# First block's output projection: five of eight weight units as seven-product units, with the spreads of their inputs on VectorE

## The chip, the cores and the metric

One core of one Trainium2 chip runs the whole program; the time is device microseconds of one launch. Three runs of the kernel before gave a median of 2053.35 us (2051.73 to 2053.61).

## The reference, cut to what matters

Three blocks follow one another on 256 tokens of width 1024, all in float32. The first block, around its end:

```python
y_ret = o_ret * jax.nn.silu(g_ret)            # 1024 features
y_lru = o_lru * jax.nn.silu(g_lru)            # 1024 features
mixed = jnp.concatenate([y_ret, y_lru], axis=-1)
h = h + jnp.einsum('bte,ed->btd', mixed, w_out)   # w_out: 2048 x 1024
return rms_norm(h, norm_out_g)
```

The second block starts with projections of that norm (q, k, v and five smaller ones), an attention over eight heads with a relative bias, and a feed-forward network. The third block has an RWKV layer, a gMLP layer, cross attention and four feed-forward networks.

## The kernel before, in words

**Weights.** All weights come from HBM in one stream of units of 1 MB (128 partitions x 2048 floats), which SyncE loads in their order of use into a ring of six slots (L2913). A slot is refilled as soon as TensorE has finished the unit in it, so the load of unit n is issued when unit n - 6 is done. The first block's units are 0 to 31: 0 to 15 for x_lru, q, k and v, 16 to 23 for the two gates (`gate_unit`, eight of them), and 24 to 31 for the output projection.

**Plain units.** In a projection unit (`p_unit`, L249 and L252; `first_unit`, L271) the unit gives 256 output features from all 1024 inputs. In a "d" unit (`d_unit`, L311) it is 256 input features by all 1024 outputs; eight of them add up in PSUM banks 4 to 7, and the last one closes these banks one after the other.

**Seven-product units.** Most units of the kernel run in another form (`fast_products`, L612). A pair of input blocks by a pair of output blocks by two halves of the tokens is a 2x2 by 2x2 block product. It is made with seven block products instead of eight. This needs sums of weight blocks, which GpSimd makes with four TENSOR_TENSORs of 128x512 for each unit (`prepare_weights`, L573, L575, L576 and L578), three of them into a "prep tile" and one in place in the ring. It needs spreads of the inputs too, made by VectorE (`spread_input`), and a combination of the seven results: ScalarE copies the first product out of PSUM (`copy_first`, L683), and VectorE makes four small additions from PSUM (`fast_sum`, L729, L733, L735 and L737). Every such unit has a number z; TensorE waits with it until `fw_ready` is 4z + 4, that is for GpSimd's fourth instruction. In the first block ten units (q, k, v; z = 0 to 9) have this form, with two prep tiles in turn.

**The first block's end.** TensorE goes through score and output products of the retention heads, mixed with the gate units, and then through the eight d units. Of these the first four read y_ret (`W[0]`, semaphore `b1_y`), the other four read y_lru (`W[7]`, `b1_y_lru`). VectorE computes both just before (L1182, L1198). As each PSUM bank is closed, `add_residual` (L479) adds it to h, multiplies by the gain (L425) and adds squares (L418); TensorE begins the next block's first unit (`first_unit`, L271) feature block by feature block, and then multiplies the squares (L393).

**GpSimd's queue, in order.** (1) The ten units of `b1_fast`. (2) One DMA that writes the bias rows of the second block's attention to HBM (L2958): the source is 8 partitions of 384 floats, each repeated 128 times. (3) A wait until that DMA has landed. (4) A wait for the last use of the decay table, then two DMAs that read those rows back, skewed, into the same table (L2964, L2965). (5) A wait for the block's h, then the load of `mem` (L2968). (6) Later `prepare_weights` of the second block's feed-forward network.

```python
pool.wait_ge(S["b2_bias_read"], 1)
pool.dma_start(bias_rows..., c.relg[0:8, :]....to_broadcast([8, P, 384])).then_inc(S["bias_loaded"], 16)
pool.wait_ge(S["bias_loaded"], 16)
pool.wait_ge(S["b1_prob"], 8)
```

Of the kernel before, what the change touches and what calls it, by code (L numbers as in the profile page):

```python
# [16 lines left out]
ALU = mybir.AluOpType  # L17
# [3 lines left out]
P = 128  # L21
# [469 lines left out]


FAST = ["b2_ffn", "l0_ffn1", "l0_ffn2", "l1_ffn1", "l1_ffn2"]
FAST_ORDER = ["b1_fast", "b2_ffn", "l0_ffn1", "l0_x", "l0_ffn2", "l1_ffn1", "gm", "l1_x", "l1_ffn2"]
PREPS = 3


def fast_counts():

    unit_of, first_out, out = [], {}, 0  # L500
    first_unit_of = {}
    for name in FAST_ORDER:
        if name == "b1_fast":
            start, units, outs = PLAN["b1_q"][0] + 2, 10, 10
        elif name == "gm":
            start, units, outs = PLAN["gm_v"][0], 22, 18
        elif name in ("l0_x", "l1_x"):
            start, units, outs = PLAN[name + "q"][0] + 2, 6, 6
        else:
            start, units, outs = PLAN[name][0] + 2, 3 * FFI - 2, 2 * (FFI - 1) + 4  # L510
        first_unit_of[name], first_out[name] = len(unit_of), out
        unit_of += range(start, start + units)
        out += outs
    return unit_of, first_unit_of, first_out
# [17 lines left out]
    return 2 if z < FAST_Z["b2_ffn"] else PREPS  # L532


def early_tile(c, z):

    if z % 2:
        flat = c.work[4][:, :, :].rearrange("p a b -> p (a b)")[:, 0:1536]
    else:
        flat = c.table[:, :, :].rearrange("p a b -> p (a b)")[:, 1536:3072]  # L540
    return flat.rearrange("p (s k n) -> p s k n", s=3, k=4)
# [247 lines left out]
def fast_residual(c, dve, name, f, scale, gain, ch):  # L789

    S, r = c.S, RESID.index(name)
    if name == "gm_out":
        g = FAST_G["gm"] + 14
    elif f is None:
        g = FAST_G[name[:-1]] + 2
    else:
        g = FAST_G[name] + 2 * (FFI - 1)

    def complete(b):
        if f is None and name != "gm_out":  # L800
# [42 lines left out]
def b1_scalar(c, act):  # L843
# [68 lines left out]
    for p in range(5):  # L912
# [9 lines left out]
        if p < 4:  # L922
# [5 lines left out]
    rms_scalar(c, act, NK["b1_out"], 0)  # L928


def b1_tensor(c, pe):
# [100 lines left out]
    gate_unit(7, lambda: means(3))  # L1032
    variances(3)
    n0, _ = PLAN["b1_out"]
    for u in range(8):
        pe.wait_ge(S["b1_y"] if u < 4 else S["b1_y_lru"], u % 4 + 1)
        src = W[0] if u < 4 else W[7]
        d_unit(c, pe, n0 + u, lambda k: src[:, 2 * (u % 4) + k, :], u == 0, u == 7,
               before_fourth=(lambda: pe.wait_ge(S["b1_var_read"], 4)) if u == 0 else None)


def b1_vector(c, dve, ch):
# [158 lines left out]
    for p in range(5):  # L1201
# [20 lines left out]
        if p == 3:  # L1222
            lru_out(0)
            lru_out(1)
    lru_out(2)
    lru_out(3)
    add_residual(c, dve, "b1_out", PLAN["b1_out"][0] + 7, 1.0, lambda b: ("norm_out_g", b))
    rms_vector(c, dve, "b1_out", c.h)


# [95 lines left out]

def b2_tensor(c, pe):
    S, nc, V, mm = c.S, c.nc, b2_views(c), c.nc.tensor.matmul
    norm_units(c, pe, "b2_q", "b1_out")

    pe.wait_ge(S["rstd_ready"], NK["b1_out"] + 1)
    for name in ("b2_k", "b2_v"):
        n0, q0 = PLAN[name]
        for u in range(2):
            p_unit(c, pe, n0 + u, q0 + u, c.h, token_major=name == "b2_v")
        if name == "b2_k":
            rms_tensor(c, pe, NK["mem"])
# [1552 lines left out]
def build(nc, x, params, consts, late_consts, stream, decay, gates, rel_bias, w_pool, bias_rows, mem, lora1,  # L2890
          lora_wa, lora_g, spatial, spatial_b, out):
    with ExitStack() as ctx:
# [57 lines left out]
        def _(pool):  # L2950
# [2 lines left out]

            pool.wait_ge(S["b1_conv"], 6)
            prepare_weights(c, pool, "b1_fast")

            pool.wait_ge(S["b2_bias_read"], 1)
            pool.dma_start(bias_rows.rearrange("h p y -> h p y"),  # L2958
# [5 lines left out]
            pool.dma_start(c.table[:, :, P:384], skewed(flat, 127, T)).then_inc(S["bias_loaded"], 16)  # L2964
            pool.dma_start(c.table[:, :, 0:P], skewed(flat, 127 + P, P)).then_inc(S["bias_loaded"], 16)  # L2965

            pool.wait_ge(S["h_ready"], HR["b1_out"])
            pool.dma_start(c.work[7][:, :, :], mem).then_inc(S["late_loaded"], 16)  # L2968

# [121 lines left out]
```

## Time and profile before

| | us |
|---|---|
| median of 3 runs | 2053.35 |
| the profiled execution, its own time | 2053.31 |
| its span, first to last instruction | 2051.5 |
| TensorE busy (matmul) | 2017.8 (98% of the span) |
| VectorE busy | 1162.4 (57%) |
| GpSimd busy | 1071.3 (52%) |
| ScalarE busy | 377.3 (18%) |
| mean granted TensorE clock | 0.993 of full speed |

A float32 matmul has two records in the trace, so a count of 256 is 128 matmuls. L numbers are lines of the kernel before. Of the time outside the span there are 1.8 us.

### The profile page before, as it was taken

The page shows a single profiled execution, that of the slowest core. Times are in us where ns is not written, and L with a number is a line of the kernel's source. Part 1 is how long each engine was busy: PE and PEld are TensorE (multiplying, and loading weights), DVE is VectorE, ACT ScalarE, POOL GpSimd, SP SyncE. Part 2 cuts the span into 40 slices and gives each one's busy share as a digit, 9 for nine tenths or more (in the row PEclk, how much of TensorE's full clock was granted, in tenths as well). Part 3 has the DMA queues.
Part 4 walks back from the last instruction along what each step waited for, and adds up shares of the span by engine and source line. Part 5 has one row for each costly group of instructions (what it writes and reads, how often), then busy time and mean ns, then how long its engine had stood idle before and what let it go on. Part 6 is the DMA issues. An engine that isn't in the chain of part 4 may idle for free.

```text
span 2051.5 us, 39961 instructions
## 1 busy us (share of the span) xinstructions
PE 2017.8 (98%) x17174; PEld 1906.2 (93%) x17174; DVE 1162.4 (57%) x2002; ACT 377.3 (18%) x787; POOL 1071.3 (52%) x815
## 2 busy tenths in 40 slices
PE   8999999999999999999999999999999999999998
PEld 7998887899998999978788999999999999999998
DVE  6866134456516774436757577726772455576752
ACT  1352022133202000023421210001000231120000
POOL 1820000368853888300001568885888677547884
PEclk9999999999999999999999999999999999999999
DMA  8463443344443444523002344444444544434441
GB/s 313 149 187 138 164 162 114 125 165 168 175 173 123 165 167 172 180 103 123 24 4 103 116 155 173 175 165 164 165 165 166 204 163 147 151 115 167 171 175 64
DMA packets 44025, 307.67 MB, mean 150 GB/s; under 512 B 5304, under 2 KB 5560, under 8 KB 8016
## 3 DMA queue, kind: packets, MB, share of 16 engines
q1 hardware_dynamic: 40752, 291.78, 39.6%
q0 software_dynamic: 2096, 7.31, 1.3%
q10 hardware_dynamic: 1008, 6.10, 0.8%
q8 instruction: 135, 2.21, 0.4%
q14 instruction: 34, 0.28, 0.1%
HBM read 302.54 MB, written 2.62 MB: 149 GB/s over the span
## 4 chain that ended last, share of the span: by engine, by line
PE 91%; DVE 6%; issue 1%; ACT 1%; DMA 0%; DVEq 0%; SPq 0%; ACTq 0%
PE ps L612 60%; PE ps L252 13%; PE ps L311 5%; PE ps L249 2%; PE ps L271 1%; PE ps L286 1%; DVE sb_work L425 1%; PE ps L1730 1%; DVE sb_xn L2667 1%; DVE sb_work L418 1%; PE ps L1755 1%; PE ps L393 0%; DVE sb_h L813 0%; DMA sb_ring<-stream 0%; PE ps L2425 0%
## 5 line engine op out<-in xcount | busy, mean ns | idle before, releaser
L612 PE MATMUL ps<-sb_work,sb_ring 128*128 128x128 f32 x4064 | 487.9, 275 | 0.3 <-DVE sb_work L2049 0.3
L612 PEld LDWEIGHTS ps<-sb_work,sb_ring 128*128 128x128 f32 x4064 | 470.6, 192 | 1.0 <-issue 0.5
L573 POOL TENSOR_TENSOR sb_table<-sb_ring 128x512 f32<-128x512 f32 x131 | 168.2, 1284 | 420.2 <-PE ps L612 196.3
L612 PE MATMUL ps<-sb_work,sb_table 128*128 128x128 f32 x2304 | 291.8, 275 | 0.0
L612 PEld LDWEIGHTS ps<-sb_work,sb_table 128*128 128x128 f32 x2304 | 274.2, 192 | 0.0
L576 POOL TENSOR_TENSOR sb_ring<-sb_ring 128x512 f32<-128x512 f32 x199 | 274.1, 1377 | 0.0
L575 POOL TENSOR_TENSOR sb_table<-sb_table,sb_ring 128x512 f32<-128x512 f32 x131 | 183.9, 1404 | 10.3
L612 PE MATMUL ps<-sb_xn,sb_ring 128*128 128x128 f32 x1536 | 187.3, 275 | 0.0
L612 PEld LDWEIGHTS ps<-sb_xn,sb_ring 128*128 128x128 f32 x1536 | 180.1, 192 | 0.6
L578 POOL TENSOR_TENSOR sb_table<-sb_ring,sb_table 128x512 f32<-128x512 f32 x131 | 175.8, 1342 | 0.0
L573 POOL TENSOR_TENSOR sb_pad<-sb_ring 128x512 f32<-128x512 f32 x63 | 80.6, 1280 | 158.8 <-PE ps L612 111.0
L252 PE MATMUL ps<-sb_work,sb_ring 128*128 128x256 f32 x736 | 162.8, 380 | 0.0
L252 PEld LDWEIGHTS ps<-sb_work,sb_ring 128*128 128x128 f32 x736 | 139.4, 190 | 20.5 <-issue 1.7
L612 PE MATMUL ps<-sb_work,sb_pad 128*128 128x128 f32 x1144 | 144.2, 275 | 0.0
L612 PEld LDWEIGHTS ps<-sb_work,sb_pad 128*128 128x128 f32 x1144 | 135.9, 192 | 0.0
L729 DVE TENSOR_TENSOR sb_t<-ps,sb_std 128x256 f32<-128x256 f32 x75 | 31.3, 417 | 148.1 <-ACT sb_std L683 148.1
L311 PE MATMUL ps<-sb_work,sb_ring 128*128 128x256 f32 x480 | 104.3, 379 | 0.8 <-DVE sb_work L2819 0.8
L311 PEld LDWEIGHTS ps<-sb_work,sb_ring 128*128 128x128 f32 x480 | 91.0, 190 | 14.1 <-DVE sb_work L2819 1.2
L683 ACT ACTIVATE sb_std<-ps 128x128 f32<-128x128 f32 x80 | 22.1, 276 | 417.7 <-PE ps L612 417.7
L575 POOL TENSOR_TENSOR sb_pad<-sb_pad,sb_ring 128x512 f32<-128x512 f32 x63 | 87.1, 1382 | 5.0
L733 DVE TENSOR_TENSOR sb_t<-ps,sb_t 128x256 f32<-128x256 f32 x100 | 42.5, 425 | 82.3 <-PE ps L612 80.5
L729 DVE TENSOR_TENSOR sb_t<-ps,sb_rstd 128x256 f32<-128x256 f32 x25 | 10.5, 422 | 138.6 <-ACT sb_rstd L683 138.6
(454 smaller groups left out, 3113.0 us busy)
## 6 DMA issues: line engine op xcount, KB each, us to landing
sb_ring<-stream SPq DMA_DIRECT2D x275, 1024.0 KB, 4.8
sb_table<-decay ACTq DMA_DIRECT2D x2, 768.0 KB, 21.0
bias_rows<-sb_relg POOLq DMA_DIRECT2D x1, 1536.0 KB, 35.2
sb_con<-consts ACTq DMA_DIRECT2D x1, 1216.0 KB, 9.6
sb_table<-lora POOLq DMA_DIRECT2D x1, 1152.0 KB, 6.0
sb_h<-x SPq DMA_DIRECT2D x2, 512.0 KB, 6.6
sb_ring<-stream SPq DMA_DIRECT2D x2, 512.0 KB, 8.6
sb_work<-gates ACTq DMA_DIRECT2D x1, 1024.0 KB, 14.1
```

Of the source, the lines that this page charges most:

```text
L249: mm = c.nc.tensor.matmul(out[:, m, :], x[:, k, m * P:m * P + P], w[:, k, :], start=k == 0, stop=k == KB - 1)
L252: mm = c.nc.tensor.matmul(out[:, m, :], w[:, k, m * P:m * P + P], x[:, k, :], start=k == 0, stop=k == KB - 1)
L271: mm = c.nc.tensor.matmul(c.bank(q)[:, m * T:m * T + T], w[:, k, m * P:m * P + P], x[:, k, :], start=k == 0 and m == 0, stop=k == KB - 1, ...
L311: mm = c.nc.tensor.matmul(c.ps[:, 4 + m // 2, (m % 2) * T:(m % 2) * T + T], w[:, k, m * P:m * P + P], x2(k), start=first and k == 0 and m ...
L573: v.tensor_tensor(s[:, 0], a[1][0], a[1][1], ALU.add).then_inc(S["fw_ready"], 1)
L575: v.tensor_tensor(s[:, 1], s[:, 0], a[0][0], ALU.subtract).then_inc(S["fw_ready"], 1)
L576: v.tensor_tensor(a[1][0], a[0][0], a[1][0], ALU.subtract).then_inc(S["fw_ready"], 1)
L578: v.tensor_tensor(s[:, 2], a[0][1], s[:, 1], ALU.subtract).then_inc(S["fw_ready"], 1)
L612: ins = mm(fast_bank(c, g, b)[:, i * P:i * P + P], *(sides[::-1] if token_major else sides), start=first and i == 0 and j == 0, stop=last ...
L683: c.nc.scalar.activation(first_product(c, g), fast_bank(c, g, 0)[:, 0:P], ACT.Copy).then_inc(c.S["fast_p1"], 1)
L729: ch.step(v.tensor_tensor(out.rearrange("p (a t) -> p a t", a=4)[:, 0:4:3, :], two[:, P:3 * P].rearrange("p (a t) -> p a t", a=2), p1, ALU ...
L733: ch.step(v.tensor_tensor(out[:, P:3 * P].rearrange("p (a t) -> p a t", a=2), two[:, 4 * P:6 * P].rearrange("p (a t) -> p a t", a=2), u2, ...
```

## The change

The weights of the last five d units are stored in the seven-product form. They are cut by output features: the ten remaining input blocks make five pairs, four groups of 256 outputs make four "parts", and the 20 (part, pair) pieces fill five units of four pieces each. TensorE does three plain units into banks 4 to 7, then the five others into banks 0 to 3, two banks for a part in turn. VectorE spreads the five pairs of y (three TENSOR_TENSORs each), adds banks 4 to 7 to h (four of 128x512), and closes each part with `fast_sum`. ScalarE copies four first products. GpSimd prepares the first of the five units ahead of the DMA that writes the bias rows, and the other four behind the two DMAs that read them back. The five units have z = 10 to 14, in two prep tiles in turn; GpSimd waits with unit z until unit z - 2 is done.

```diff
@@ GpSimd @@
             pool.wait_ge(S["b1_conv"], 6)
             prepare_weights(c, pool, "b1_fast")
+            pool.wait_ge(S["b1_m_ready"], 8)
+            prepare_weights(c, pool, "b1_out", slice(0, 1))
 
             pool.wait_ge(S["b2_bias_read"], 1)
             pool.dma_start(bias_rows.rearrange("h p y -> h p y"),
...
             pool.dma_start(c.table[:, :, 0:P], skewed(flat, 127 + P, P)).then_inc(S["bias_loaded"], 16)
 
+            prepare_weights(c, pool, "b1_out", slice(1, None))
             pool.wait_ge(S["h_ready"], HR["b1_out"])
             pool.dma_start(c.work[7][:, :, :], mem).then_inc(S["late_loaded"], 16)
@@ TensorE @@
-    for u in range(8):
-        pe.wait_ge(S["b1_y"] if u < 4 else S["b1_y_lru"], u % 4 + 1)
-        src = W[0] if u < 4 else W[7]
-        d_unit(c, pe, n0 + u, lambda k: src[:, 2 * (u % 4) + k, :], u == 0, u == 7,
+    for u in range(OUT_PLAIN):
+        pe.wait_ge(S["b1_y"], u + 1)
+        d_unit(c, pe, n0 + u, lambda k: W[0][:, 2 * u + k, :], u == 0, False,
                before_fourth=(lambda: pe.wait_ge(S["b1_var_read"], 4)) if u == 0 else None)
+    z0, g = FAST_Z["b1_out"], FAST_G["b1_out"]
+    pe.wait_ge(S["b1_y"], 4)
+    pe.wait_ge(S["b1_y_lru"], OUT_PLAIN)
...
+    for u in range(OUT_PAIRS):
+        pe.wait_ge(S["fw_ready"], 4 * (z0 + u) + 4)
+        at = 4 * u
+        while at < 4 * u + 4:
+            part = at // OUT_PAIRS
+            pairs = range(at, min(4 * u + 4, OUT_PAIRS * part + OUT_PAIRS))
+            if at % OUT_PAIRS == 0 and part > 1:
+                pe.wait_ge(S["fast_read"], g - 1)
+            if u == 1 and part == 0:
+                pe.wait_ge(S["b1_y_lru"], 4)
+            end = pairs[-1] % OUT_PAIRS == OUT_PAIRS - 1
+            ins = fast_products(c, pe, n0 + OUT_PLAIN + u, z0 + u, pairs,
...
+                                at % OUT_PAIRS == 0, end, spread_of(pairs[-1]) if part == 0 else None)
+            if end and part < 3:
+                ins.then_inc(S["bank_complete"], 1)
...
@@ second block, TensorE @@
+    pe.wait_ge(S["fast_read"], FAST_G["b1_out"] + 3)
     norm_units(c, pe, "b2_q", "b1_out")
     pe.wait_ge(S["rstd_ready"], NK["b1_out"] + 1)
+    pe.wait_ge(S["fast_read"], FAST_G["b1_out"] + 4)
@@ VectorE @@
+    def spread_out(k):
+        p = k + OUT_PLAIN
+        dve.wait_ge(S["b1_y" if p < 4 else "b1_y_lru"], p % 4 + 1)
+        y4, yt4 = (x.rearrange("p (a t) -> p a t", a=4) for x in (out_pair(c, k), out_spread(c, k)))
+        v.tensor_tensor(yt4[:, 0:2, :], y4[:, 1:4:2, :], y4[:, 0:2, :], ALU.subtract).then_inc(S["b1_spread"], 1)
+        dve.wait_ge(S["b1_spread"], 4 + 3 * k + 1)
+        v.tensor_tensor(yt4[:, 2, :], y4[:, 3, :], yt4[:, 0, :], ALU.subtract).then_inc(S["b1_spread"], 1)
+        dve.wait_ge(S["b1_spread"], 4 + 3 * k + 2)
+        v.tensor_tensor(yt4[:, 3, :], y4[:, 2, :], yt4[:, 2, :], ALU.subtract).then_inc(S["b1_spread"], 1)
     lru_out(2)
     lru_out(3)
-    add_residual(c, dve, "b1_out", PLAN["b1_out"][0] + 7, 1.0, lambda b: ("norm_out_g", b))
+    for k in range(OUT_PAIRS):
+        spread_out(k)
+    c.wait_done(dve, PLAN["b1_out"][0] + OUT_PLAIN - 1)
+    for b in range(4):
+        h = c.h[:, 2 * b:2 * b + 2, :]
+        ch.step(v.tensor_tensor(h, h, c.ps[:, 4 + b, :].rearrange("p (m t) -> p m t", m=2), ALU.add))
+    fast_residual(c, dve, "b1_out", None, 1.0, lambda b: ("norm_out_g", b), ch)
@@ prep tiles @@
 def early_tile(c, z):
-    if z % 2:
+    if z >= FAST_Z["b1_out"]:
+        flat = c.work[1 if z % 2 else 8][:, :, :].rearrange("p a b -> p (a b)")[:, 0:1536]
+    elif z % 2:
```

## Rows read from the trace of the kernel before

**Rows 1.** the page: busy time of the engines over the span

```profile
PE 2017.8 (98%) x17174; PEld 1906.2 (93%) x17174; DVE 1162.4 (57%) x2002; ACT 377.3 (18%) x787; POOL 1071.3 (52%) x815
```

**Rows 2.** TensorE in order of time, 195.6 to 300 (start us, us, what)

```profile
196.37 55.42 PE L311 MATMUL ps<-sb_work,sb_ring 128*128 128x256 f32 x256
251.62 7.07 PE L271 MATMUL ps<-sb_work,sb_ring 128*128 128x256 f32 x32
258.52 1.03 PE L393 MATMUL ps<-sb_work,sb_con 128*128 128x256 f32 x4
```

**Rows 3.** GpSimd in order of time, 100 to 260

```profile
105.79 1.72 POOL L578 TENSOR_TENSOR sb_table<-sb_ring,sb_table 128x512 f32<-128x512 f32 x1
108.11 1.31 POOL L573 TENSOR_TENSOR sb_work<-sb_ring 128x512 f32<-128x512 f32 x1 [0.60 <-PE ps L612]
...
112.08 1.44 POOL L578 TENSOR_TENSOR sb_work<-sb_ring,sb_work 128x512 f32<-128x512 f32 x1
113.47 1.10 POOL L2958 DMA_DIRECT2D bias_rows<-sb_relg  x1
185.78 0.92 POOL L2964 DMA_DIRECT2D sb_table<-bias_rows  x1 [71.20 <-DVE sb_hid L1210]
...
253.00 0.56 POOL L2968 DMA_DIRECT2D sb_work<-mem  x1 [65.42 <-DVE sb_h L479]
```

**Rows 4.** TensorE in order of time: one seven-product unit, next one's start

```profile
60.42 1.95 PE L612 MATMUL ps<-sb_xn,sb_ring 128*128 128x128 f32 x16
...
66.67 0.50 PE L612 MATMUL ps<-sb_xn,sb_ring 128*128 128x128 f32 x3
```

**Rows 5.** SyncE's load of unit 27, and its time to landing (last number)

```profile
175.52 0.33 SPq L2913 DMA_DIRECT2D sb_ring<-stream  x1
...
sb_ring<-stream SPq DMA_DIRECT2D x1, 1024.0 KB, 4.8
```

**Rows 6.** the page, DMA issues: the write of the bias rows, us to landing

```profile
bias_rows<-sb_relg POOLq DMA_DIRECT2D x1, 1536.0 KB, 35.2
```

**Rows 7.** GpSimd in order of time, 380 to 387: a preparation beside an idle VectorE

```profile
381.05 1.26 POOL L573 TENSOR_TENSOR sb_table<-sb_ring 128x512 f32<-128x512 f32 x1 [61.07 <-DMA sb_ring<-stream]
...
384.86 1.27 POOL L578 TENSOR_TENSOR sb_table<-sb_ring,sb_table 128x512 f32<-128x512 f32 x1
```

**Rows 8.** DMA queues in the stretch 128 to 132: packets, MB, share of 16 engines

```profile
q0 software_dynamic: 43, 0.20, 47.2%
q1 hardware_dynamic: 8, 0.05, 2.9%
```

**Rows 9.** DMA issues, 180 to 200: one read of the bias rows, us to landing

```profile
sb_table<-bias_rows POOLq DMA_DIRECT2D x1, 1024.0 KB, 7.9
```

**Rows 10.** TensorE in order of time and its granted clock (third number), 861 to 866

```profile
862.33 15.74 PE L286 MATMUL ps<-sb_work,sb_ring 128*128 128x256 f32 x64 [1.59 <-DVE sb_work L2640]
...
865.00:866.00 1.00, 1.00 (x4) 0.62 0.64 230
```

**Rows 11.** TensorE's busy time and granted clock in stretches of 2 us

```profile
980.00:982.00 2.00, 0.00 (x0) 0.95 0.00 0
982.00:984.00 2.00, 1.77 (x7) 0.50 0.00 0
...
988.00:990.00 2.00, 2.00 (x66) 0.84 0.00 0
```

**Rows 12.** DMA issues, 112 to 116: a ring load beside the write, us to landing

```profile
sb_ring<-stream SPq DMA_DIRECT2D x1, 1024.0 KB, 24.7
```

**Rows 13.** VectorE in order of time, 182 to 247

```profile
184.19 1.01 DVE L1210 TENSOR_TENSOR sb_hid<-ps,sb_table 128x384 f32<-128x384 f32 x2
...
246.64 0.69 DVE L479 SCALAR_TENSOR_TENSOR sb_h<-ps,sb_h 128x512 f32<-128x512 f32 x1 [41.26 <-PE ps L311]
```

**Rows 14.** TensorE after a seven-product residual: first unit and norm, 1380 to 1400

```profile
1391.56 7.07 PE L271 MATMUL ps<-sb_work,sb_ring 128*128 128x256 f32 x32
1398.85 1.13 PE L393 MATMUL ps<-sb_work,sb_con 128*128 128x256 f32 x4 [0.21 <-DVE sb_work L418]
```

More of the change, by code:

```diff
@@ L493 @@
 FAST = ["b2_ffn", "l0_ffn1", "l0_ffn2", "l1_ffn1", "l1_ffn2"]
-FAST_ORDER = ["b1_fast", "b2_ffn", "l0_ffn1", "l0_x", "l0_ffn2", "l1_ffn1", "gm", "l1_x", "l1_ffn2"]
+FAST_ORDER = ["b1_fast", "b1_out", "b2_ffn", "l0_ffn1", "l0_x", "l0_ffn2", "l1_ffn1", "gm", "l1_x", "l1_ffn2"]
 PREPS = 3
+OUT_PAIRS = 5
+OUT_PLAIN = 8 - OUT_PAIRS
 def fast_counts():
@@ L504, in fast_counts @@
             start, units, outs = PLAN["b1_q"][0] + 2, 10, 10
+        elif name == "b1_out":
+            start, units, outs = PLAN[name][0] + OUT_PLAIN, OUT_PAIRS, 4
         elif name == "gm":
@@ L532, in tiles, with out_pair, out_spread @@
     return 2 if z < FAST_Z["b2_ffn"] else PREPS
+def out_pair(c, k):
+    p = k + OUT_PLAIN
+    return c.work[0 if p < 4 else 7][:, 2 * (p % 4):2 * (p % 4) + 2, :].rearrange("p j t -> p (j t)")
+def out_spread(c, k):
+    p = k + OUT_PLAIN
+    return c.work[3 if p < 4 else 4][:, 2 * (p % 4):2 * (p % 4) + 2, :].rearrange("p j t -> p (j t)")
 def early_tile(c, z):
-    if z % 2:
+    if z >= FAST_Z["b1_out"]:
+        flat = c.work[1 if z % 2 else 8][:, :, :].rearrange("p a b -> p (a b)")[:, 0:1536]
+    elif z % 2:
         flat = c.work[4][:, :, :].rearrange("p a b -> p (a b)")[:, 0:1536]
@@ L793, in fast_residual @@
         g = FAST_G["gm"] + 14
+    elif name == "b1_out":
+        g = FAST_G[name]
     elif f is None:
@@ L799, in complete @@
     def complete(b):
-        if f is None and name != "gm_out":
+        if name == "b1_out":
+            if b < 3:
+                dve.wait_ge(S["bank_complete"], 3 * DPROJ.index(name) + b + 1)
+            else:
+                c.wait_done(dve, PLAN[name][0] + 7)
+        elif f is None and name != "gm_out":
             c.wait_done(dve, PLAN[name][0] + b)
@@ L927, in b1_scalar @@
                                  ACT.Square).then_inc(S["b1_cen_sq"], 1)
-    rms_scalar(c, act, NK["b1_out"], 0)
+    for b in range(4):
+        copy_first(c, act, FAST_G["b1_out"] + b)
+        act.wait_ge(S["h_ready"], b + 1)
+        squares(c, NK["b1_out"], b, c.h)
+    rms_root(c, act, NK["b1_out"])
 def b1_tensor(c, pe):
@@ L1034, in b1_tensor, with spread_of @@
     n0, _ = PLAN["b1_out"]
-    for u in range(8):
-        pe.wait_ge(S["b1_y"] if u < 4 else S["b1_y_lru"], u % 4 + 1)
-        src = W[0] if u < 4 else W[7]
-        d_unit(c, pe, n0 + u, lambda k: src[:, 2 * (u % 4) + k, :], u == 0, u == 7,
+    for u in range(OUT_PLAIN):
+        pe.wait_ge(S["b1_y"], u + 1)
+        d_unit(c, pe, n0 + u, lambda k: W[0][:, 2 * u + k, :], u == 0, False,
                before_fourth=(lambda: pe.wait_ge(S["b1_var_read"], 4)) if u == 0 else None)
+    z0, g = FAST_Z["b1_out"], FAST_G["b1_out"]
+    pe.wait_ge(S["b1_y"], 4)
+    pe.wait_ge(S["b1_y_lru"], OUT_PLAIN)
+    for u in range(4):
+        c.wait_read(pe, qg + 4 + u)
+    def spread_of(k):
+        return lambda: pe.wait_ge(S["b1_spread"], 4 + 3 * (k + 1))
+    for u in range(OUT_PAIRS):
[10 more added lines that the diff above has]
+            ins = fast_products(c, pe, n0 + OUT_PLAIN + u, z0 + u, pairs,
+                                lambda k, j, t: out_pair(c, k % OUT_PAIRS)[:, j * T + t * P:j * T + t * P + P],
+                                lambda k, m: out_spread(c, k % OUT_PAIRS)[:, m * P:m * P + P], g,
+                                at % OUT_PAIRS == 0, end, spread_of(pairs[-1]) if part == 0 else None)
+            if end and part < 3:
+                ins.then_inc(S["bank_complete"], 1)
+            g += end
+            at = pairs[-1] + 1
+        ins.then_inc(S[f"unit_done{(n0 + OUT_PLAIN + u) % UNITS}"], 1)
 def b1_vector(c, dve, ch):
@@ L1224, in b1_vector @@
             lru_out(1)
+    def spread_out(k):
+        p = k + OUT_PLAIN
+        dve.wait_ge(S["b1_y" if p < 4 else "b1_y_lru"], p % 4 + 1)
[5 more added lines that the diff above has]
+        v.tensor_tensor(yt4[:, 3, :], y4[:, 2, :], yt4[:, 2, :], ALU.subtract).then_inc(S["b1_spread"], 1)
     lru_out(2)
     lru_out(3)
-    add_residual(c, dve, "b1_out", PLAN["b1_out"][0] + 7, 1.0, lambda b: ("norm_out_g", b))
+    for k in range(OUT_PAIRS):
+        spread_out(k)
+    c.wait_done(dve, PLAN["b1_out"][0] + OUT_PLAIN - 1)
+    for b in range(4):
+        h = c.h[:, 2 * b:2 * b + 2, :]
+        ch.step(v.tensor_tensor(h, h, c.ps[:, 4 + b, :].rearrange("p (m t) -> p m t", m=2), ALU.add))
+    fast_residual(c, dve, "b1_out", None, 1.0, lambda b: ("norm_out_g", b), ch)
     rms_vector(c, dve, "b1_out", c.h)
@@ L3038 @@
         units += p_units(cut[i])
-    units += d_units(a["w_out"])
+    units += d_units(a["w_out"][:256 * OUT_PLAIN]) + fast_d_units(a["w_out"][256 * OUT_PLAIN:])
     w2 = a["w_in_2"][0]
```

## The prediction

> **What bounds the kernel now.** I read the page first. TensorE is busy for 98% of the span [rows 1], so the question is what each part does to TensorE's own sequence. Next I read TensorE in order of time around the change. The eight plain units run without a gap for 256 records, the next block's first unit begins at 251.62, and its norm product begins at 258.52 [rows 2]. TensorE sets the end throughout this stretch, and a microsecond that it loses or gains here should reach the end. Third I read GpSimd's queue in order of time, since the change puts two pieces of work into it. Before the change it holds a single write of the bias rows at 113.47, then stands idle, and reads them back at 185.78 [rows 3]. None of that delays TensorE now.
>
> **What it removes.** Eight plain units take 251.62 - 196.37 = 55.25 us, 6.906 us each [rows 2]. A seven-product unit without anything between takes 66.67 - 60.42 = 6.25 us [rows 4]. Five units at 0.656 us less each are **-3.28 us**. As long as nothing waits, that is the whole gain.
>
> **The first preparation.** Unit 27 is the first seven-product unit. Its load is issued at 175.52 and lands 4.8 us later [rows 5], at 180.32. GpSimd then makes four instructions. A preparation beside a busy VectorE took 112.08 + 1.44 - 108.11 = 5.41 us [rows 3], so this one ends at 185.73, long before TensorE wants it at 196.37 + 3 x 6.906 = 217.09. By itself it costs nothing.
>
> **What is queued behind it.** The write of the bias rows stood at 113.47 and now goes behind this preparation, to 185.73. It took 35.2 us from issue to landing [rows 6], and GpSimd waits for the landing. So GpSimd is released at 220.93. It issues the two reads at 0.92 us each, by the first of them [rows 3], to 222.77. Only then comes the preparation of unit 28. VectorE is nearly idle by then, and such a preparation took 384.86 + 1.27 - 381.05 = 5.08 us [rows 7], so it ends at 227.85. TensorE wants unit 28 at 217.09 + 6.25 = 223.34. It **waits 4.51 us**. Behind the waiting TensorE stands everything else, so this cost is paid in full. Bounds: the copy may take 31.4 us, its 1536 KB at the 0.20 MB in 4 us that it moved [rows 8], and nothing for its start; then the wait is 0.7 us. At the other end, both preparations may run at 1.72 us an instruction, 6.88 us each [rows 3], and GpSimd may be held for all of the 7.9 us in which the first read landed [rows 9]. Then the wait is 4.51 + 1.47 + 1.80 + 7.9 = 15.7 us. I take 4.51, since each of its terms is a row of the same kind of instruction.
>
> **The clock after that wait.** After 1.59 us of idle time TensorE ran at 0.50 of its clock (1.2 instead of 2.4 GHz) until inside the stretch 865 to 866, and 64 records that started at 862.33 took 15.74 us [rows 10]. In full clock two plain units take 13.81 us [rows 2] and end about 0.16 us after their last issue (7.07 - 6.906 [rows 2]), together 13.97. The fall cost 1.77 us there. After another idle stretch the clock was 0.50 from 982 until inside 988 to 990 [rows 11], about 6.6 us of which half is lost, 3.3 us. A wait of 4.5 us is longer than either idle stretch, so I expect a fall. I take **+1.77 us**, because the work behind it is large matmuls in both cases; the bounds are 0 and 3.3. The Trainium skill ("TensorE: Matmul & The Clock Gate", "HAM oscillation") warns against idle gaps between matmul bursts, since the clock then returns to its lower level. By that rule the change gives back more than the wait itself, and the rows agree.
>
> **The later preparations.** Unit 29's can start at once behind unit 28's, in the other tile. Those of units 30 and 31 each start when a tile comes free, at the end of units 28 and 29, and must fit beside one unit of 6.25 us. At 5.08 to 5.41 us they do: 0. At 6.88 each would cost 0.6 us. The loads of units 29, 30 and 31 are issued at about 196.4, 203.3 and 210.2, each as one of the units before frees its slot. Beside the write of the bias rows a load took 24.7 us [rows 12], which makes 221.1, 228.0 and 234.9; GpSimd wants them at 227.9, about 235.9 and about 242: 0.
>
> **VectorE and ScalarE.** The spreads are 15 small instructions. VectorE idles 41.26 us until 246.64 [rows 13], so from 205.38 on, and TensorE needs the first four spreads only in unit 27, from 217.09 on. The four additions of banks 4 to 7 are like the one of 0.69 us at 246.64 [rows 13], under 3 us behind the last plain unit, and are covered by unit 27. Both cost 0. If that cover were gone, they would cost about 6 and 3 us. GpSimd's first preparation now lies beside VectorE's work up to 185.2 [rows 13]. This may delay the probabilities that TensorE needs at about 186.4. It costs nothing in the sum up to a few microseconds, as TensorE then comes later to unit 28, whose time GpSimd sets.
>
> **The block's end.** After a seven-product residual the norm product began 7.29 us after the first unit (1398.85 - 1391.56 [rows 14]), against 6.90 here [rows 2]; it waited for squares on VectorE. There GpSimd was preparing further weights beside it. Here GpSimd has finished and waits for h. So I take 0, with 0.39 us as the upper bound. The load of `mem` at 253.00 [rows 3] moves some 2 us behind TensorE; TensorE has four more units of 6.9 us in front of the product that needs it: 0. TensorE's added waits on `fast_read` ask for sums that are a whole part old: 0.
>
> **The sum.** -3.28 + 4.51 + 1.77 = **+3.0 us**. Against the profiled execution's own 2053.31 us (span 2051.5 and 1.8 around it) that is 2056.3 us. This execution stands at the median, 2053.35, so nothing is to be corrected. A measurement of this kernel can tell about 0.2%, 4.1 us, from no change, so the forecast falls within it, on its slow side.
>
> **The rivals.**
> *The copy lands in time.* The write of the bias rows moves away from the stretch where it met other loads, and could be much quicker. Then unit 28 waits for nothing, the clock stays, and the gain of 3.28 us or nearly all of it remains: 2050.2 us with no wait, 2050.7 with 0.5. For it: the reads, of 1024 KB, landed in 7.9 us [rows 9]. Against it: the write used 47.2% of 16 engines' time and moved only 0.20 MB in 4 us while the ring's queue used 2.9% [rows 8], so its slowness is its own. The point from which it decides is a landing below 35.2 - 4.5 = 30.7 us. The Trainium skill ("DMA: Bandwidth & Descriptors", "Why a DMA increments its semaphore by 16 and not by 1") says that the number of DMA engines used divides the slowest dimension, which here is 8. By that rule the copy keeps eight of sixteen engines wherever it is put, and the share of 47.2% agrees. Chance 0.12.
> *The clock holds.* The wait is there but the clock does not fall, or only for a moment: 2053.31 - 3.28 + 4.51 = 2054.5 us. For it: only two falls are shown, and the matmuls ahead of them were others. Against it: both idle stretches were shorter than this one. Chance 0.15.
> *GpSimd comes much later* (the one on the slower side). The instruction behind the two reads is held while their descriptors are made, or preparation 1 and 2 run slow beside VectorE and DMA. At 3 us of it and the larger clock loss of 3.3 us: -3.28 + 7.5 + 3.3 = +7.5, 2060.8 us. It decides for "slower" once GpSimd is 1.1 us later than in my sum (4.1 - 3.0). For it: the trace of before shows no instruction behind a DMA on GpSimd while it is in flight. Against it: the reads' own spans are under 1 us. Chance 0.20.
> *Two prep tiles are too few.* Units 30 and 31 wait 0.6 us each on top of the forecast: 2057.5 us. Chance 0.05.
>
> **How the numbers follow.** The forecast has 0.48, around 2056.3, mostly from 2054.8 to 2058.5. Over +4.1 us lie most of the third rival (0.18), a quarter of the forecast's spread (0.12) and half of the last rival (0.03): slower 0.33. To be faster by over 0.2% the change would have to gain 4.1 us where its whole gain is 3.28: 0.02. The rest, 0.65, is within 0.2%. The range from 2051.8 to 2061.0 leaves out the copy that lands in time (0.12) and the end of the third rival (0.06).
>
> **What would show each step.** Five units on L612 with about 6.25 us each and no L311 behind the third unit. A gap of about 4.5 us in TensorE near 223, released by GpSimd's fourth instruction, with the write of the bias rows issued near 186 and landing near 221. A granted clock of 0.50 for some microseconds around 225. No wait at L271 or L393. The forecast is wrong if the write lands under 31 us, if there is a gap before unit 27 or at units 30 and 31, or if the clock stays at 1.00.

## The result, and the profile after

| | before | after |
|---|---|---|
| median of 14 runs each, side by side | 2051.55 us | 2057.05 us |
| ratio, 95% interval | | 1.0027 (1.0019 to 1.0035) |
| span of the profiled execution | 2051.5 us | 2056.7 us |
| the eight units, first L311 to next block's L271 | 251.62 - 196.37 = 55.25 us | 255.48 - 195.51 = 59.97 us |

The change makes the kernel slower by 0.27%, about 5.5 us. The forecast was 3.0 us slower, in a range from 2051.8 to 2061.0 us. In these 14 runs the kernel before is 1.8 us below the median that the forecast started from, so the differences are the better comparison: 5.5 us against 3.0. They agree in sign, and the forecast is too small by 2.5. One of the changed kernel's 14 runs took 2582.66 us at a mean granted clock of 0.751; it is left out of the ratio, and without it the median is 2056.89.

GpSimd in order of time in the changed kernel (start us, us, engine, line, what, and in brackets the idle time before it and what ended it), the counterpart of [rows 3]:

```profile
111.22 1.45 POOL L596 TENSOR_TENSOR sb_work<-sb_ring,sb_work 128x512 f32<-128x512 f32 x1
179.69 1.26 POOL L591 TENSOR_TENSOR sb_work<-sb_ring 128x512 f32<-128x512 f32 x1 [67.02 <-DMA sb_ring<-stream]
...
183.93 1.72 POOL L596 TENSOR_TENSOR sb_work<-sb_ring,sb_work 128x512 f32<-128x512 f32 x1
185.60 1.10 POOL L3035 DMA_DIRECT2D bias_rows<-sb_relg  x1
220.53 0.92 POOL L3041 DMA_DIRECT2D sb_table<-bias_rows  x1 [33.83 <-DMA bias_rows<-sb_relg]
...
222.35 1.27 POOL L591 TENSOR_TENSOR sb_work<-sb_ring 128x512 f32<-128x512 f32 x1
...
226.14 1.26 POOL L596 TENSOR_TENSOR sb_work<-sb_ring,sb_work 128x512 f32<-128x512 f32 x1
```

Read it from the bottom. Unit 28's preparation ends at 227.40. It began only at 222.35, behind the two reads, and these began only when the write had landed: 33.83 us in which GpSimd stood still. The write was issued at 185.60, behind unit 27's preparation. This is the chain of the forecast, step by step.

TensorE in order of time in the same stretch, the counterpart of [rows 2]:

```profile
195.51 20.88 PE L311 MATMUL ps<-sb_work,sb_ring 128*128 128x256 f32 x96
216.23 1.95 PE L630 MATMUL ps<-sb_work,sb_ring 128*128 128x128 f32 x16
...
220.70 1.95 PE L630 MATMUL ps<-sb_work,sb_ring 128*128 128x128 f32 x16
227.46 1.22 PE L630 MATMUL ps<-sb_work,sb_ring 128*128 128x128 f32 x4 [4.81 <-POOL sb_work L596]
...
253.69 1.95 PE L630 MATMUL ps<-sb_work,sb_ring 128*128 128x128 f32 x16
255.48 7.07 PE L271 MATMUL ps<-sb_work,sb_ring 128*128 128x256 f32 x32
262.39 1.03 PE L393 MATMUL ps<-sb_work,sb_con 128*128 128x256 f32 x4
```

Three plain units, one seven-product unit, a wait of 4.81 us, and four more units. L630 is the line that was L612. The norm product (L393) follows the first unit by 262.39 - 255.48 = 6.91 us, so the block's end costs nothing.

TensorE's busy time and granted clock in stretches of 2 us (from:to, length, busy us, records, clock as a share of full speed, DMA share, GB/s), the counterpart of [rows 10] and [rows 11]:

```profile
222.00:224.00 2.00, 0.65 (x6) 1.00 0.92 317
224.00:226.00 2.00, 0.00 (x0) 1.00 0.99 403
226.00:228.00 2.00, 0.54 (x2) 0.69 1.01 416
228.00:230.00 2.00, 2.00 (x12) 0.50 0.88 367
230.00:232.00 2.00, 2.00 (x11) 0.50 0.49 197
232.00:234.00 2.00, 2.00 (x13) 0.60 0.14 53
234.00:236.00 2.00, 2.00 (x20) 1.00 0.00 0
```

TensorE is fully busy from 228 on, but with 11 to 13 records in 2 us instead of 20: the clock was granted at 0.50, 1.2 instead of 2.4 GHz. Beyond the wait the stage is 59.97 - 51.97 - 4.81 = 3.19 us longer than its work, where 51.97 is three plain units and five others, 3 x 6.906 + 5 x 6.25. Nearly all of that is the clock (more below).

### The profile page after: what moved, and what is told of

It reads as the page before. It is cut to its first block, busy times and chain, and to the rows that moved or that the text cites. A ratio compares the mean times of both kernels' runs of the same rounds, so it can differ in the third digit from the quotient of the medians.

```text
span 2056.7 us, 40270 instructions
## 1 busy us (share of the span) xinstructions
PE 2016.2 (98%) x17294; PEld 1908.9 (93%) x17294; DVE 1177.1 (57%) x2037; ACT 378.3 (18%) x791; POOL 1096.8 (53%) x835
## 4 chain that ended last, share of the span: by engine, by line
PE 89%; DVE 6%; DMA 2%; issue 1%; ACT 1%; POOL 1%; DVEq 0%; SPq 0%; POOLq 0%; ACTq 0%
PE ps L630 61%; PE ps L252 12%; PE ps L311 2%; PE ps L249 2%; DMA bias_rows<-sb_relg 2%; PE ps L271 1%; PE ps L286 1%; DVE sb_work L425 1%; DVE sb_work L418 1%; PE ps L1805 1%; DVE sb_xn L2742 1%; DMA sb_ring<-stream 1%; PE ps L1830 1%; PE ps L393 0%; PE ps L2464 0%
## 5 line engine op out<-in xcount | busy, mean ns | idle before, releaser
L630 PE MATMUL ps<-sb_work,sb_ring 128*128 128x128 f32 x4224 | 509.7, 276 | 5.1 <-POOL sb_work L596 4.8
L630 PEld LDWEIGHTS ps<-sb_work,sb_ring 128*128 128x128 f32 x4224 | 491.4, 193 | 6.0 <-POOL sb_work L596 5.0
L630 PE MATMUL ps<-sb_work,sb_table 128*128 128x128 f32 x2304 | 291.8, 275 | 0.0
L594 POOL TENSOR_TENSOR sb_ring<-sb_ring 128x512 f32<-128x512 f32 x204 | 280.5, 1375 | 0.0
L630 PEld LDWEIGHTS ps<-sb_work,sb_table 128*128 128x128 f32 x2304 | 274.2, 192 | 0.0
L630 PE MATMUL ps<-sb_xn,sb_ring 128*128 128x128 f32 x1536 | 187.3, 275 | 0.0
L630 PEld LDWEIGHTS ps<-sb_xn,sb_ring 128*128 128x128 f32 x1536 | 180.1, 192 | 0.6
L252 PE MATMUL ps<-sb_work,sb_ring 128*128 128x256 f32 x736 | 162.8, 380 | 0.0
L252 PEld LDWEIGHTS ps<-sb_work,sb_ring 128*128 128x128 f32 x736 | 139.4, 190 | 20.5 <-issue 1.7
L630 PE MATMUL ps<-sb_work,sb_pad 128*128 128x128 f32 x1144 | 144.2, 275 | 0.0
L630 PEld LDWEIGHTS ps<-sb_work,sb_pad 128*128 128x128 f32 x1144 | 135.9, 192 | 0.0
L252 PEld LDWEIGHTS ps<-sb_xn,sb_ring 128*128 128x128 f32 x384 | 72.7, 190 | 13.0 <-issue 3.5
L252 PE MATMUL ps<-sb_xn,sb_ring 128*128 128x256 f32 x384 | 84.6, 379 | 0.0
## 6 DMA issues: line engine op xcount, KB each, us to landing
bias_rows<-sb_relg POOLq DMA_DIRECT2D x1, 1536.0 KB, 34.6
```

The lines of the kernel that those rows point to most:

```text
L252: mm = c.nc.tensor.matmul(out[:, m, :], w[:, k, m * P:m * P + P], x[:, k, :], start=k == 0, stop=k == KB - 1)
L594: v.tensor_tensor(a[1][0], a[0][0], a[1][0], ALU.subtract).then_inc(S["fw_ready"], 1)
L630: ins = mm(fast_bank(c, g, b)[:, i * P:i * P + P], *(sides[::-1] if token_major else sides), start=first and i == 0 and j == 0, stop=last ...
```

## The experiments

All ratios are to the kernel before, run beside each version on the same chip. "The stage" is the eight units as above, from each profile. The theory: the form saves 3.28 us, and GpSimd's order takes it back as a wait of TensorE and a fall of its clock.

**The changed kernel again.** No edit.

> The changed kernel once more, on the chip of the next three runs. Theory (GpSimd's order): TensorE waits 4.8 us for unit 28's weights near 222, then runs some microseconds at half clock; 0.15 to 0.35% above the kernel before. Rival (the seven-product form itself costs something at its start or end): the same time, but a loss without that wait.

Measured: 1.0021 (1.0011 to 1.0032). The stage took 255.59 - 196.22 = 59.37 us with a wait of 5.56, so 59.37 - 51.97 - 5.56 = 1.84 us are left beyond the wait, though the wait was longer than in the first profile. The sum of the two is nearly the same in both (8.00 and 7.40), their shares are not. The granted clock in single stretches of 1 us shows why, first in the first profile, then in this one:

```profile
226.00:227.00 1.00, 0.00 (x0) 0.88 1.00 410
...
233.00:234.00 1.00, 1.00 (x8) 0.71 0.00 0
```

```profile
225.00:226.00 1.00, 0.00 (x0) 0.70 1.02 406
...
232.00:233.00 1.00, 1.00 (x10) 0.89 0.47 184
```

By these shares the clock was at 0.50 from about 226.8 to 233.6 in the first profile, where TensorE worked again from 227.46: 6.1 us at half speed, 3.1 us lost. In this one it was at 0.50 from about 225.4 to 232.2, and TensorE worked from 228.92: 3.3 us at half speed, 1.6 us lost. More of the fall lay inside the wait, where it costs nothing. These are estimates from the shares. They are 0.1 to 0.2 us smaller than what the subtraction leaves, since that also holds TensorE's restart (two profiles below with a wait and a clock of 1.00 leave 0.28 and 0.29 us).

**The write first.**

```diff
             prepare_weights(c, pool, "b1_fast")
-            pool.wait_ge(S["b1_m_ready"], 8)
-            prepare_weights(c, pool, "b1_out", slice(0, 1))
-
             pool.wait_ge(S["b2_bias_read"], 1)
             pool.dma_start(bias_rows...).then_inc(S["bias_loaded"], 16)
+
+            pool.wait_ge(S["b1_m_ready"], 8)
+            prepare_weights(c, pool, "b1_out", slice(0, 1))
+
             pool.wait_ge(S["bias_loaded"], 16)
```

> The write of the bias rows goes ahead of the preparation of unit 27, its wait stays behind it. Theory (order in GpSimd's queue): the write is issued near 113 and landed long before 185, unit 28 is prepared near 195, TensorE has no wait and no fall of its clock near 222; the eight units take 51.97 us instead of 55.25, so about -3.3 us, -0.16% against the kernel before, and about -8 us against the changed kernel. Rival (the form itself costs): the time stays within 1 us of the changed kernel's, +0.2% or more above before.

Measured: 0.9985 (0.9977 to 0.9994), 2048.48 us against 2050.93 in the median. GpSimd and then TensorE in order of time:

```profile
115.15 1.10 POOL L3032 DMA_DIRECT2D bias_rows<-sb_relg  x1
182.09 1.27 POOL L591 TENSOR_TENSOR sb_work<-sb_ring 128x512 f32<-128x512 f32 x1 [65.84 <-DMA sb_ring<-stream]
...
188.79 0.93 POOL L3042 DMA_DIRECT2D sb_table<-bias_rows  x1 [0.72 <-issue]
...
192.71 1.26 POOL L591 TENSOR_TENSOR sb_work<-sb_ring 128x512 f32<-128x512 f32 x1 [2.10 <-DMA sb_ring<-stream]
```

```profile
198.04 20.88 PE L311 MATMUL ps<-sb_work,sb_ring 128*128 128x256 f32 x96
...
250.02 7.07 PE L271 MATMUL ps<-sb_work,sb_ring 128*128 128x256 f32 x32
```

The stage takes 51.98 us, as worked out, with no wait. The write took 35.4 us here too, but had landed by about 150.6, and GpSimd asks for it only behind unit 27's preparation, which ends at 188.07. So moving one DMA in GpSimd's queue turns the change from slower to faster: the loss is in the order, not in the form. The rival (the form itself costs something) is out.

**The late write in the kernel before.** Plain units; the write stands behind the wait for the decay table.

```diff
+            pool.wait_ge(S["b1_prob"], 8)
             pool.dma_start(bias_rows...).then_inc(S["bias_loaded"], 16)
             pool.wait_ge(S["bias_loaded"], 16)
-            pool.wait_ge(S["b1_prob"], 8)
```

> The kernel before, plain units, with the write of the bias rows behind the wait for the decay table, so near 186. Theory: the write takes 33 to 36 us here too, delays nothing on TensorE since GpSimd prepares nothing in this stretch, and the time is that of the kernel before within 0.05%. Rival (the late write slows TensorE or VectorE by its DMA traffic): the time rises by 2 us or more, and the eight plain units take more than 55.25 us.

Measured: 1.0002 (0.9993 to 1.0012). The write was issued at 183.48 and took 34.3 us, and the stage 249.60 - 194.34 = 55.26 us. A late write alone costs nothing; it needs a preparation behind it, for which TensorE waits.

**The write in halves.** The order of the changed kernel.

```diff
-            pool.dma_start(bias_rows..., c.relg[0:8, :]....to_broadcast([8, P, 384])).then_inc(S["bias_loaded"], 16)
-            pool.wait_ge(S["bias_loaded"], 16)
+            for i in range(2):
+                pool.dma_start(bias_rows[:, 64 * i:64 * i + 64, :],
+                               c.relg[0:8, :]....to_broadcast([8, 64, 384])).then_inc(S["bias_loaded"], 16)
+            pool.wait_ge(S["bias_loaded"], 32)
```

VectorE's later wait for the bias goes from 48 to 64, for the one DMA more.

> The order of the changed kernel, but the write of the bias rows goes as two DMAs of 64 repeats each. Theory (one such DMA keeps 8 of 16 DMA engines, the other half can use the rest): both have landed about 18 to 22 us after the first issue instead of 34.6, GpSimd is free near 206, no wait at unit 28: -3.3 us against before. Rival (the source, 8 partitions, or the other traffic sets the pace): landing stays near 35 us, the wait near 4.8 us and the time at +0.25%.

Measured: 1.0014 (1.0005 to 1.0024). The theory of the expectation fell. The halves landed 31.4 us after their issue in the median, and GpSimd was released at 218.57, 32.8 us after the first issue. The DMA queues in the stretch 204 to 208 (packets, MB, share of 16 engines), first in the changed kernel, then with the halves:

```profile
q0 software_dynamic: 45, 0.21, 48.7%
q1 hardware_dynamic: 64, 0.46, 28.0%
```

```profile
q0 software_dynamic: 46, 0.21, 92.9%
```

The halves do keep sixteen engines instead of eight (92.9% against 48.7%), and they move the same 0.21 MB in 4 us. So the number of engines is not what limits the write, and since twice the busy share moves no more bytes, most of that share must be time in which a packet waits. TensorE's wait shrank only to 2.63 us, and in this profile the clock stayed at 1.00 behind it:

```profile
225.51 0.71 PE L630 MATMUL ps<-sb_work,sb_ring 128*128 128x128 f32 x4 [2.63 <-POOL sb_work L596]
```

The stage took 250.63 - 195.75 = 54.88 us, which is 51.97 + 2.63 + 0.28. The profiled execution was the fastest of twelve (2049.54 us); the others reach up to 2056.81, with a median of 2053.44. They have no trace, only a mean granted clock over the whole run: 0.993 to 0.996 in the six fastest and 0.992 to 0.995 in the six slowest. That points to the clock, but not to a place, so whether it fell in this stage stays open.

**The source on 128 partitions.** The order of the changed kernel. Each head's row stands on sixteen partitions and is written eight times from each (`rel_bias` is handed in with its columns repeated sixteen times).

```diff
-    nc.tensor.matmul(c.ps[0:8, 5, 0:384], c.relb[0:32, :], c.c("bucket_hot")[0:32, :], ...)
+    nc.tensor.matmul(c.ps[:, 5, 0:384], c.relb[0:32, :], c.c("bucket_hot")[0:32, :], ...)
...
-            pool.dma_start(bias_rows..., c.relg[0:8, :]....to_broadcast([8, P, 384]))
+            pool.dma_start(bias_rows.rearrange("h (r i) y -> (h r) i y", i=8),
+                           c.relg[:, :]....to_broadcast([P, 8, 384]))
```

> The order of the changed kernel, but the bias rows stand on 128 partitions (each head's row sixteen times, one matmul as before with a wider left operand) and each partition's row is written 8 times instead of 128. Theory (the few source partitions set the pace of the write): it lands within 4 to 12 us of its issue instead of 34.6, GpSimd is free near 200, no wait at unit 28, the eight units take about 52.0 us, and the time is -0.12 to -0.2% of the kernel before. Rival (the writes to HBM or the 1.5 KB rows set the pace): landing stays above 25 us and the time at +0.1% or more.

Measured: 0.9991 (0.9981 to 1.0001). First the row of the DMA issues, then GpSimd in order of time:

```profile
bias_rows<-sb_relg POOLq DMA_DIRECT2D x1, 1536.0 KB, 11.1
```

```profile
185.63 0.89 POOL L3035 DMA_DIRECT2D bias_rows<-sb_relg  x1
196.99 0.91 POOL L3041 DMA_DIRECT2D sb_table<-bias_rows  x1 [10.47 <-DMA bias_rows<-sb_relg]
...
198.79 1.28 POOL L591 TENSOR_TENSOR sb_work<-sb_ring 128x512 f32<-128x512 f32 x1
```

The same bytes to the same place, in the same order of GpSimd's queue, land in 11.1 us instead of 34.6. TensorE does not wait, and the stage is 247.67 - 195.69 = 51.98 us. The queue of the write in the stretch 192 to 194 (2 us, against 4 us in the rows above):

```profile
q0 software_dynamic: 183, 0.79, 95.5%
```

The packets have about the size that they had before (0.79 MB in 183, 0.21 MB in 45), so their size is not the limit either. Together with the halves, which doubled the engines and brought only 2 us, this points to the eight source partitions: 0.21 MB in 4 us are 52 GB/s. The edit also makes each partition write its row 8 times instead of 128, and into 128 places of the destination at once; no run separates these from the number of partitions. The Trainium skill has a rule that fits, under "SBUF — State Buffer", "Door 1: The DMA port swizzle": partitions 0 to 3 lie on one DMA port and 4 to 7 on another, and a port gives about 27 GB/s. Eight partitions are then two ports, an estimate of 54 GB/s by that page, and the 52 GB/s of the trace agree.

The time is only 0.09% under before, with an interval that reaches from the full gain to none. In the profiled execution the rest went into the third block. TensorE's granted clock in stretches of 5 us there:

```profile
1060.00:1065.00 5.00, 4.88 (x93) 0.50 0.01 3
1065.00:1070.00 5.00, 5.00 (x159) 0.50 0.02 3
```

The change does not touch this place. The kernel before has the fall in its own profile (0.87 and 0.50 in the same stretches), and the late write in the kernel before does not (1.00 in both). From the second block's first unit to the unit on L271 that begins near 1110 the work is the same in all twelve profiles, and it takes from 857.9 to 863.9 us. One profile and a median of twelve runs can therefore differ by some microseconds, whatever the stage shows.

**GpSimd held by extra work, short and long.** The queue with the write first, and additions of 128x512 into the idle prep tile ahead of unit 28's preparation, 21 or 24 of them.

```diff
+            c.wait_loaded(pool, FAST_UNIT[FAST_Z["b1_out"] + 1])
+            done, idle = prep_tile(c, FAST_Z["b1_out"]), prep_tile(c, FAST_Z["b1_out"] + 1)
+            for i in range(21):
+                nc.gpsimd.tensor_tensor(idle[:, 0], done[:, 0], done[:, 1], ALU.add).then_inc(S["decay_loaded"], 1)
+                pool.wait_ge(S["decay_loaded"], 49 + i)
             prepare_weights(c, pool, "b1_out", slice(1, None))
```

> The queue of the run with the write first, and 21 extra GpSimd additions of 128x512 into the idle prep tile ahead of unit 28's preparation, so that this ends about 1 us (0.3 to 2) behind TensorE's want. Theory (the wait itself is paid, the clock falls only after a longer one): the stage takes 52.0 us plus the wait, clock at 1.00, time -2 us against before. Rival (any wait here brings a fall of the clock): the stage takes 2 us or more above the wait.

> As the run before with 24 additions, a wait of about 5 us (4 to 6), with the write of the bias rows long landed. Theory (wait plus a fall of the clock make up the change's loss, whatever holds GpSimd): the stage takes 52.0 us plus the wait plus 1.8 to 3.3 us with the clock at 0.50 for some us; time +0.15 to +0.3% against before, as the changed kernel. Rival (the late write's DMA traffic is part of the loss): the time is 2 us or more under the changed kernel's.

Measured: 1.0029 (1.0019 to 1.0040) and 1.0043 (1.0030 to 1.0056). Neither run shows what a wait of its chosen length costs, because TensorE waited for something else. The only wait of the stage with 21 additions, in TensorE's order of time, and the first of VectorE's five spreads in two kernels, first with the write first alone, then with the additions beside it:

```profile
225.30 5.00 PE L630 MATMUL ps<-sb_work 128*128 128x128 f32 x24 [5.45 <-DVE sb_work L1290]
```

```profile
206.97 0.42 DVE L1286 TENSOR_TENSOR sb_work<-sb_work 128x256 f32<-128x256 f32 x1
207.42 0.29 DVE L1288 TENSOR_TENSOR sb_work<-sb_work 128x128 f32<-128x128 f32 x1
207.75 0.29 DVE L1290 TENSOR_TENSOR sb_work<-sb_work 128x128 f32<-128x128 f32 x1
```

```profile
212.31 1.48 DVE L1286 TENSOR_TENSOR sb_work<-sb_work 128x256 f32<-128x256 f32 x1
213.83 1.24 DVE L1288 TENSOR_TENSOR sb_work<-sb_work 128x128 f32<-128x128 f32 x1
215.10 1.30 DVE L1290 TENSOR_TENSOR sb_work<-sb_work 128x128 f32<-128x128 f32 x1
```

A spread instruction of 128x128 goes from 0.29 to 1.3 us while GpSimd adds back to back, about the length of one of its instructions (the 128x256 one kept 0.41 us in the other four spreads). The five spreads ended at 228.15 instead of 211.98, and the seven-product form needs four of them in its first unit. So the cover that the forecast named for the spreads holds only as long as GpSimd is quiet there. The stage took 256.93 - 197.18 = 59.75 us = 51.97 + 5.45 + 2.33 with 21 additions. With 24 it took 256.75 - 195.55 = 61.20 us: 51.97, the same wait for VectorE (5.46), a second one of 1.11 for unit 28's weights, and 2.66. The clock fell to 0.50 behind the long wait in both, with the write landed long before and with VectorE, not GpSimd, as the releaser.

**GpSimd held by a wait.** The queue with the write first. GpSimd begins unit 28's preparation when VectorE has made its four additions of banks 4 to 7, in the second kernel with two additions of its own behind that, beside an idle VectorE.

```diff
+            pool.wait_ge(S["vector_step"], c.plain_added)
             prepare_weights(c, pool, "b1_out", slice(1, None))
```

> The queue of the run with the write first; GpSimd does no extra work, but starts unit 28's preparation only when VectorE has made its four additions of banks 4 to 7. That ends it about 2.0 us (1.6 to 2.4) behind TensorE's want. Theory (a wait of this length lies at the edge, where the clock falls in some executions only): TensorE waits 2 us once, the runs spread over two levels, one 2 us and one 4 to 5 us above the run with the write first; median -0.05 to +0.1% against before. Rival (no fall at this length): all runs 2 us above the run with the write first, -0.05% against before.

> As the run before with two GpSimd additions of 128x512 beside an idle VectorE, so a wait of about 4.7 us (4.3 to 5.1), and the write of the bias rows long landed. Theory (wait plus fall of the clock make up the change's whole loss): the stage takes 52.0 us, the wait and 1.5 to 3.3 us more, the clock shows 0.50 behind the wait, and the time is +0.15 to +0.3% against before. Rival (the late write's DMA traffic is part of the loss): 2 us or more under the changed kernel, so at most +0.1% against before.

Measured for the short one: 1.0006 (0.9995 to 1.0016). Wait 1.83 us, clock 1.00, stage 251.38 - 197.29 = 54.09 = 51.97 + 1.83 + 0.29. The runs lie between 2048.19 and 2055.21 us without two levels, and the kernel before itself spreads over 2047.3 to 2057.3 beside them. So the expectation of two levels can be neither confirmed nor denied, and the median is higher than the stage explains.

Measured for the long one: 1.0020 (1.0009 to 1.0031). TensorE in order of time, and its clock in stretches of 2 us:

```profile
229.74 0.81 PE L630 MATMUL ps<-sb_work,sb_ring 128*128 128x128 f32 x4 [4.51 <-POOL sb_work L596]
```

```profile
228.00:230.00 2.00, 0.26 (x2) 1.00 0.74 311
230.00:232.00 2.00, 2.00 (x12) 0.55 0.00 0
232.00:234.00 2.00, 2.00 (x13) 0.59 0.00 0
234.00:236.00 2.00, 2.00 (x20) 1.00 0.00 0
```

The stage is 256.48 - 198.09 = 58.39 us: 51.97, the wait of 4.51, and 1.91 beyond it. By the shares above the clock was at 0.50 from about 230.2 to 233.6, all of it with TensorE at work, so 1.7 of the 1.91 us are the clock. The write of the bias rows had landed long before, and the loss against before is about that of the changed kernel (0.20% against 0.21% and 0.27%, each to about 0.1%). So the DMA traffic of the late write is not needed for the loss; a share of it below 2 us would not show here.

**Six pairs.** The queue with the write first, `OUT_PAIRS = 6`, and another sign for the end of the second part, which now falls on the end of a unit (a score matmul far ahead makes up for one increment of `bank_complete`, not shown).

```diff
-OUT_PAIRS = 5
+OUT_PAIRS = 6
...
-            if end and part < 3:
+            if end and part in (0, 2):
                 ins.then_inc(S["bank_complete"], 1)
...
-            if b < 3:
-                dve.wait_ge(S["bank_complete"], 3 * DPROJ.index(name) + b + 1)
+            if b in (0, 2):
+                dve.wait_ge(S["bank_complete"], 2 + b // 2)
             else:
-                c.wait_done(dve, PLAN[name][0] + 7)
+                c.wait_done(dve, PLAN[name][0] + (OUT_PLAIN + 2 if b == 1 else 7))
```

> The queue of the run with the write first, and six of eight units in the seven-product form. Theory (TensorE's work sets the end, each unit in this form saves 0.656 us): 51.3 us for the eight units, no wait above 0.3 us, time 0.6 us under the run with the write first, so -0.16 to -0.22% against before. Rival (with one plain unit less, VectorE's spreads or additions are late, or the two prep tiles are too few): a wait of 1 us or more in TensorE between the third unit and the next block, and no gain over the run with the write first.

Measured: 0.9977 (0.9966 to 0.9987), 2045.73 us against 2050.21 in the median. The stage takes 247.10 - 195.77 = 51.33 us, against 2 x 6.906 + 6 x 6.25 = 51.31 worked out, and there is no wait in it. This is the fastest version run, and its whole interval lies below the kernel before. That it beats five pairs is read from the stage (0.65 us less); the intervals of the two ratios overlap.

The stage of each profile in one table (us):

| kernel | stage | waits | beyond 51.97 and waits | ratio |
|---|---|---|---|---|
| before | 55.25 | 0 | plain units | 1 |
| changed | 59.97 | 4.81 | 3.19 | 1.0027 |
| changed, again | 59.37 | 5.56 | 1.84 | 1.0021 |
| late write in the kernel before | 55.26 | 0 | plain units | 1.0002 |
| held by extra work, short | 59.75 | 5.45 | 2.33 | 1.0029 |
| held by extra work, long | 61.20 | 5.46 + 1.11 | 2.66 | 1.0043 |
| write in halves | 54.88 | 2.63 | 0.28 | 1.0014 |
| held by a wait | 54.09 | 1.83 | 0.29 | 1.0006 |
| held longer | 58.39 | 4.51 | 1.91 | 1.0020 |
| source on 128 partitions | 51.98 | 0 | 0 | 0.9991 |
| write first | 51.98 | 0 | 0 | 0.9985 |
| six pairs | 51.33 | 0 | 0 (its own sum is 51.31) | 0.9977 |

Each stage is one execution, each ratio a median of ten to fourteen runs. They agree within the intervals for most kernels. The halves, the kernel held by a wait and the one with the long extra work are 2 to 3 us slower than their stage says, which the spread in the third block can cover but does not prove.

## Why the prediction was right or wrong

**What it removes** (3.28 us): right to 0.01 us, by the stage of 51.98 in the two kernels without a wait.

**What is queued behind it** (a wait of 4.51 us): right in its mechanism and nearly in its size. Each step against its row after: unit 27's preparation 185.65 - 179.69 = 5.96 us (5.41 foreseen), because its last two instructions ran at 1.72 beside VectorE; the write 34.6 (35.2); unit 28's preparation 227.40 - 222.35 = 5.05 (5.08). The wait was 4.81 us, in the second profile 5.56.

**The clock** (1.77 us): the fall came, but its size is not settled by the wait. Beyond the waits of 4.81, 5.56 and 4.51 us the stage lost 3.19, 1.84 and 1.91 us, of which the clock is about 3.1, 1.6 and 1.7. So the term was mis-sized in the first profile and near in the other two. The forecast took one end of a span from 1.8 to 3.3 by its own two rows. In the first profile this term and the wait make the stage 4.72 us longer where 3.0 were forecast; in the second it is 4.12 us.

The ground that the forecast gave for the fall does not hold. It read [rows 10] as a fall after 1.59 us of idle time. But the clock was at 0.50 before that idle time began, as two rows of the kernel before show:

```profile
857.84 1.05 PE L380 MATMUL ps<-sb_con,sb_work 128*128 128x1 f32 x8 [0.19 <-ACT sb_work L350]
859.00:860.00 1.00, 0.48 (x2) 0.50 1.03 328
```

TensorE had made narrow matmuls of one column (L380) from 854.92 on. The idle stretch of [rows 11], 2.20 us long, came behind small matmuls of 64x64 too. Behind large matmuls a wait of 2.63 us left the clock at 1.00, though it is longer than both. So "longer than either idle stretch" proved nothing, and that a fall came at 4.81 us was in part luck; the forecast's own reservation, that the matmuls ahead were others, was the better reading.

The remaining difference in span of that pair of profiles (5.2 us in all; the changed one's stage also began 0.86 us earlier, so 1.3 us lie behind it) is in the third block. The eight records of L380 took 1.87 us there, 1.05 before, and L286 with 64 records took 16.48 us, 15.74 before [rows 10]. That is the clock's fall in that place, which meets the work differently from one execution to the next: L286 takes 15.99 us in the late write in the kernel before and 16.61 where GpSimd is held by a wait. The change does not touch it.

**The chances.** The forecast thought a time within 0.2% of before likeliest, with 0.65. The measured 0.27% (0.19 to 0.35) lies in the part beyond, which had 0.33.

**The rivals.** *The copy lands in time* did not happen. The argument against it, that the write's slowness is its own, was right: it took 34.3 us beside other traffic in another kernel too. But the reason given with it was wrong. The share of 47.2% [rows 8] agrees with eight engines, and the engines are not the limit, as the halves show; the source on 128 partitions points to the eight source partitions. Only the conclusion was saved, since both give the same time for this change. (Its time without a wait should read 2053.31 - 3.28 = 2050.0 us, not 2050.2.) *The clock holds* is true for waits of 1.83 and 2.63 us in one profile each, and was not seen behind the five waits of 4.5 us or more. *GpSimd comes much later* did not happen, as instructions behind the two reads started at once (222.35 behind 221.44 + 0.89). *Two prep tiles are too few* did not happen: units 30 and 31 had no wait.

**VectorE and ScalarE, the block's end:** 0, as forecast. But the cover of the spreads is thinner than it looked: GpSimd working beside them stretched them from 5 us to 15.8.

## What to carry to other kernels

When work is put into an in-order queue, look at what then stands behind it, at each wait in that queue, and who waits for the last of it. A slow transfer that is hidden today is hidden only where it stands: issue it as soon as its source is ready, and wait for it as late as its reader allows. TensorE's waits of 4.5 to 5.6 us cost 6.4 to 8.0 us each here, because the clock fell as well.

## What the runs showed of the hardware

- A write to HBM from 8 SBUF partitions moved 0.21 MB in 4 us (52 GB/s), whether as one DMA, with the sixteen DMA engines 48.7% busy, or as two, with them 92.9% busy. From 128 partitions, in packets of about the same size, the same 1536 KB landed in 11.1 us instead of 34.6. A high busy share of the DMA engines does not mean that they are the limit.
- Back-to-back GpSimd additions with two inputs in SBUF stretched VectorE's two-input subtractions of 128x128 from 0.29 to 1.3 us, while its RECIPROCAL with one input kept its 3.34 us.
- Behind large matmuls, waits of TensorE of 1.83 and 2.63 us left its clock at 1.00 in the profiles taken; in five profiles with waits of 4.5 to 5.6 us it fell to 0.50. In the three of them worked out above the fall cost 1.6 to 3.1 us, depending on how much of it lay inside the wait. Behind narrow matmuls of one column the clock fell near 859 before any long wait.
- The same work outside the change took 857.9 to 863.9 us in twelve profiles, with falls of the clock in the third block in some and not in others.
